# Zero fill of the expert slots: in parts during the scan, in place of at once in attention

## The edit

GpSimd's program of the scan now zeroes the tile. From step 1 on it issues, ahead of each step's own work, a tenth of the 88 copies (every tenth block from that step's number on), and after the last step the remaining tenth; then it waits for all copies before the stage ends. The GpSimd program of attention is gone, and with it attention's zero tile and its semaphores. The same blocks are written with the same zeros.

```diff
-def mixing_scan(kit, steps, half_decay, y_out):
+def mixing_scan(kit, steps, half_decay, y_out, xb, yb):
...
         pair_mask = sb("pair_mask", (P, 2, 2, P))
+        zero, blank, blank_out = sb("zero", (P, D)), sem("blank"), sem("blank_out")
...
         @block.gpsimd
         def _(pool):
+            nc.gpsimd.memset(zero[:], 0.0).then_inc(blank, 1)
+            blocks = [t[s:s + P, :] for t in (xb, yb) for s in range(0, t.shape[0], P)]
             pool.wait_ge(masks_in, 48)
+            pool.wait_ge(blank, 1)
             for n in range(NT):
+                for b in blocks[n::NT] if n else ():
+                    pool.dma_start(b, zero[:]).then_inc(blank_out, 16)
                 for d in two:
                     pool.wait_ge(pair_masked, n * 8 + 4 * d + 4)
...
                     pool.wait_ge(small_t_first[d], n + 1)
+            for b in blocks[0::NT]:
+                pool.dma_start(b, zero[:]).then_inc(blank_out, 16)
+            pool.wait_ge(blank_out, 16 * len(blocks))
...
-def attention(kit, p, y_all, xb, yb):
+def attention(kit, p, y_all):
...
-        zero = sb("zero", (P, D))
-        zeroed, zero_out = sem("zeroed"), sem("zero_out")
...
-        @block.gpsimd
-        def _(pool):
-
-            nc.gpsimd.memset(zero[:], 0.0).then_inc(zeroed, 1)
-            pool.wait_ge(zeroed, 1)
-            blocks = [xb[s:s + P, :] for s in range(0, xb.shape[0], P)] + [yb[s:s + P, :] for s in range(0, yb.shape[0], P)]
-            for b in blocks:
-                pool.dma_start(b, zero[:]).then_inc(zero_out, 16)
-            pool.wait_ge(zero_out, 16 * len(blocks))
```

More of the change, by code:

```diff
@@ L2386, in program @@
             mixing_inputs(kit, p, steps, half_decay, gate, bonus)
-            mixing_scan(kit, steps, half_decay, y_steps)
+            mixing_scan(kit, steps, half_decay, y_steps, xb, yb)
         mixing_out(kit, y_steps, gate, bonus, y_all)
-        attention(kit, p, y_all, xb, yb)
+        attention(kit, p, y_all)
         x = st.enter_context(nc.sbuf_tensor("x", [P, KD, N], F32))
```

## The program it belongs to

```python
for i in range(DEPTH):
    h_l, h_c = modulate(x, ...), modulate(ctx, ...)
    if i % 2 == 0:
        o_l, o_c = even_mixer(h_l, h_c, ...)   # rwkv7 scan | attention, then w_out
    else:
        o_l = fourier_mixer(h_l, w_out_fourier[j])
    x = x + g1 * o_l
    ...
    x = x + g2 * moe_ffn(...)

def moe_ffn(h, ...):
    ...
    slot_tok = jnp.full((n_blocks * MOE_BLOCK,), n_tok, jnp.int32).at[dest].set(tok_sorted.astype(jnp.int32))
    h_pad = jnp.concatenate([h, jnp.zeros((1, d), h.dtype)], axis=0)
    xb = h_pad[slot_tok].reshape(n_blocks, MOE_BLOCK, d)     # unused slots are zero rows
    yb = lax.map(lambda a: swiglu(a[0], w_gate[a[1]], w_up[a[1]], w_down[a[1]]), (xb, block_e))
    y_asg = yb.reshape(n_blocks * MOE_BLOCK, d)[dest] * w_sorted[:, None]
```

## Where the time went without the edit

| quantity | value |
|---|---|
| time, median of 3 (lowest to highest) | 4784.23 us (4781.06 to 4789.29) |
| profiled execution: its time, span | 4789.5 us, 4788.0 us |
| granted TensorE clock, mean | 0.838 |
| TensorE matmul busy | 3886.6 us (81%) |
| TensorE weight load busy | 2741.5 us (57%) |
| VectorE busy | 1487.6 us (31%) |
| ScalarE busy | 822.2 us (17%) |
| GpSimd busy | 382.6 us (8%) |
| DMA | 561.18 MB, mean 117 GB/s |
| software DMA queue (GpSimd's issues) | 175.66 MB, 9.7% of the 16 engines' span |

### Its profile

How to read it: one execution, slowest core, us unless ns; L and a number is a source line. 1 busy time by engine, 2 the same in 40 slices (tenths; PEclk the granted TensorE clock), 3 DMA queues, 4 the chain that set the end, 5 groups by cost and what they waited for, 6 DMA issues and landing times. The chain is left out here.

```text
span 4788.0 us, 82782 instructions
## 1 busy us (share of the span) xinstructions
PE 3886.6 (81%) x36294; PEld 2741.5 (57%) x36294; DVE 1487.6 (31%) x2979; ACT 822.2 (17%) x1295; POOL 382.6 (8%) x527
## 2 busy tenths in 40 slices
PE   4995446888888755888886879899997788899995
PEld 2882225766777632555554744677775463477774
DVE  2433454445444523444443321001101433011112
ACT  2113330111011114322321031100001202100001
POOL 0000000000000003000000002200001000300001
PEclk7997665777667767888987989999998899999997
DMA  5225771001000036400002210666663111376754
GB/s 201 76 78 192 233 226 72 30 34 51 29 29 32 10 103 239 190 1 1 2 0 80 65 55 32 231 214 222 217 214 138 44 35 54 133 273 232 247 194 178
DMA packets 278426, 561.18 MB, mean 117 GB/s; under 512 B 18496, under 2 KB 119504, under 8 KB 275296
## 3 DMA queue, kind: packets, MB, share of 16 engines
q1 hardware_dynamic: 230080, 380.77, 23.5%
q0 software_dynamic: 48032, 175.66, 9.7%
HBM read 409.15 MB, written 147.23 MB: 116 GB/s over the span
## 5 line engine op out<-in xcount | busy, mean ns | idle before, releaser
L2148 PEld LDWEIGHTS experts_ps<-experts_xt,experts_wg 128*128 128x128 f32 x2176 | 330.1, 195 | 29.9 <-issue 27.5
L2148 PE MATMUL experts_ps<-experts_xt,experts_wg 128*128 128x192 f32 (+2 forms) x2176 | 343.1, 317 | 4.1 <-ACT experts_xt L2221 2.1
L2148 PE MATMUL experts_ps<-experts_xt,experts_wu 128*128 128x192 f32 (+2 forms) x2176 | 330.9, 310 | 0.0
L2148 PEld LDWEIGHTS experts_ps<-experts_xt,experts_wu 128*128 128x128 f32 x2176 | 322.7, 190 | 0.0
L2177 PE MATMUL experts_ps<-experts_wd,experts_hid 128*128 128x512 f32 x512 | 251.4, 648 | 1.5 <-issue 1.5
L1398 PEld LDWEIGHTS at_ps<-at_v_tok,at_prob_t 128*128 128x128 f32 x1344 | 190.4, 224 | 97.8 <-DVE at_rot_sin L1532 56.4
L1398 PE MATMUL at_ps<-at_v_tok,at_prob_t 128*128 (+1 forms) x1344 | 197.5, 310 | 58.4 <-DVE at_rot_sin L1532 44.5
L1425 PE MATMUL at_ps<-at_nrm 96*128 96x512 f32 (+1 forms) x416 | 209.1, 646 | 3.4 <-DVE at_nrm L1535 3.4
L2268 DVE TENSOR_TENSOR experts_hid<-experts_act_g,experts_ps 128x384 f32<-128x384 f32 (+1 forms) x64 | 33.4, 521 | 549.3 <-PE experts_ps L2148 315.1
L1527 DVE COPY at_prob_t<-at_ps 128x512 f32<-128x512 f32 (+1 forms) x208 | 117.1, 586 | 279.5 <-PE at_ps L1393 278.0
L759 PE MATMUL ms_ps<-ms_data 64*128 64x256 f32 x640 | 143.7, 587 | 52.0 <-DVE ms_am L995 29.5
(11 more groups left out here) (367 smaller groups left out, 6574.8 us busy)
## 6 DMA issues: line engine op xcount, KB each, us to landing
experts_wg<-in_moe_gate SPq DMA_DIRECT2D x34, 2048.0 KB, 9.2
experts_wu<-in_moe_up SPq DMA_DIRECT2D x34, 2048.0 KB, 14.1
experts_wd<-in_moe_down SPq DMA_DIRECT2D x34, 2048.0 KB, 10.0
mi_mod_w<-in_mod_w POOLq DMA_DIRECT2D x16, 2048.0 KB, 10.1
steps<-mi_kinds SPq DMA_DIRECT2D x80, 320.0 KB, 4.6
ms_data<-steps SPq DMA_DIRECT2D x20, 1280.0 KB, 8.3
xb<-at_zero POOLq DMA_DIRECT2D x44, 512.0 KB, 21.6
yb<-at_zero POOLq DMA_DIRECT2D x44, 512.0 KB, 57.3
```

Of the source, the lines that this page charges most:

```text
L2148: mm = nc.tensor.matmul(to[:, f, 0:cols], w[:, k, at], xt[:, k, 0:cols], start=k == 0, stop=k == KD - 1)
```

## Measured

The edit cost 0.73% of the run time.

| | before | changed |
|---|---|---|
| time, median of 3 | 4784.23 us | 4820.4 us (4815.39 to 4823.31) |
| ratio | 1 | 1.0073, 95% interval 1.005 to 1.0096 |
| span of the profiled execution | 4788.0 us | 4818.9 us |
| granted clock, mean | 0.838 | 0.835 |

What follows compares the result with a forecast made beforehand. TensorE was taken to set attention's pace, with its instruction stream exposed in the scan. 4784 us before, plus 8 us for longer scan waits, minus 1 us gained in attention, gave 4791 us, range 4777 to 4815.

Steps and rivals of the forecast that it cites:

- The fill costs attention next to nothing, so its removal frees 0 to 2 us: Attention: nothing on the chain waits for the 46 MB fill; moving it frees at most 5, rather 0 to 2 us.
- 351 against 371 matmuls: Attention: matmuls in 100 us with the fill running against the next 100 us; difference taken as at most 5 us gain.
- GpSimd's issues fall in its idle time and make no mask late: Scan: 4.8 us of issues a step fall in GpSimd's idle time of up to 70.5 us; next mask not late.
- The last part delays no barrier: Scan's end: the last part of the copies starts about 100 us before the scan ends, so no barrier waits.
- TensorE's instruction stream is what is exposed: Scan: 1956 matmuls in 80 us, against 351 in 100 us in attention, leave TensorE's instruction supply exposed; 8 us loss.
- Its size, 8 us: Scan: ten parts each lengthen two or three TensorE issue waits, ten times 0.8, or 8 us lost.
- The 0.3 us: Scan: assumed lengthening of each of two or three TensorE issue waits per part of the copies.
- 34.6 us: Scan: TensorE's issue waits before the change, 19 pieces, cited as showing its instruction stream exposed.
- The clock was put at nothing on the losing side: Whole kernel: the sum has no clock loss; a somewhat better clock appears only in the faster case, 4777 us.

Runs made afterwards that it cites:

- one-row copies: Changed kernel with each of the 88 scan copies cut to one 4 KB row, full zero fill back in attention: 4789.81 us, 0.9991 of before.

## Review

### Why the prediction was wrong

The forecast was 4791 us, no measurable change likeliest; the kernel took 4820.4 us, 36 us over before. The main cause, by runs and trace: each part of the zero fill puts eight or nine copies of 512 KB in line at once, while TensorE works through its run of 32x32 products or comes up to it. In that run TensorE uses up its instructions as fast as they are fetched, in packets of 16 KB about 3.5 us apart. With the copies queued the next packet comes late, in the fourth part 7.8 us after the last, and TensorE stands still with all its operands ready. Over two profiles of each kernel the scan's mean length went from 1003.0 to 1037.2 us: 26.5 us of it is TensorE's idle time (193.5 to 220.0 us), 7.7 us its busy time at a lower granted clock.

Point by point:

- **The fill costs attention next to nothing, so its removal frees 0 to 2 us.** Right, and for the reason given. With the fill in attention its heads took 742.19 us, with it gone 741.75 us, with fill and one-row copies in the scan 741.60 us. The first profile of before, at 749.44 us, would have given 7.7 us to the change; its last 61 us of heads ran at a granted clock of 0.81, those of the changed kernel at 0.94, long after the copies were done. The 351 against 371 matmuls that were offered as an upper bound of 5 us were no effect of the fill: in the same two stretches of the heads the changed kernel, with no copies there, has 349 and 359, and a second profile of before, with all the copies in the first stretch, has 349 and 359 too.
- **GpSimd's issues fall in its idle time and make no mask late.** Right. With the issues left in the scan and their bytes taken out, the kernel took 0.9991 of the time before (0.9971 to 1.001). GpSimd waited 784.5 us for VectorE's masks there, and 793.0 us with the change.
- **The last part delays no barrier.** Right: its last issue is at 1642.3 us, a landing takes at most 11.4 us, and the scan's last store is issued at 1754.3 us.
- **TensorE's instruction stream is what is exposed.** The mechanism was right. **Its size, 8 us, is the step that failed.** It was put as two or three waits per part, each 0.3 us longer. What happened: in eight of the ten parts one wait, in one of them two, grew by 1.0 to 4.2 us, 23.4 us together. The 0.3 us rested on no row. Two readings were to be had from the kernel before. First, the forecast took TensorE's issue waits from one line of the program, 34.6 us; over all lines of the scan they are 134.9 us. The 40 longest of them, each over 2 us from the start of a matmul to the start of the next, end 2.2 to 3.3 us after the start of a packet of instructions. So in its small products TensorE already stood waiting for the next fetch, and what makes a fetch later there is paid in full. Second, what a fetch meets is what the DMA engines have to do at that moment and not their mean load: 0.21 in the changed scan, but 0.79 to 0.90 in three of its parts (763 to 777, 1043 to 1057 and 1439 to 1453 us).
- **The clock was put at nothing on the losing side.** With the change TensorE worked at the lower of its two levels for longer: of the scan, 584.5 and 597.4 us were at 1.2 GHz in the two profiles of before, 632.5 and 636.7 us in the two of the change, and 735.5 us with twice the bytes. The busy time of the same 22,656 matmuls went up by 7.7 us in the mean. How much of that the change caused is open: with one-row copies, which cost no time, it was 612.5 us at 1.2 GHz, and the matmuls took 815.3 us against 817.1 us with the change.

Three comparisons single out the cause. The same bytes in the same ten parts, issued some 60 us later in each step where TensorE does wide products: 0.9991 of the time before (0.9968 to 1.0014). The same bytes at the same place but one copy in flight at a time: 0.9999 (0.9968 to 1.0031). Twice the bytes in the same parts: 1.0187 (1.016 to 1.0215), packets of instructions mostly 7.0 to 7.8 us apart, and twenty gaps over 3.5 us where the change has four. So it takes both large copies issued at once and a stretch that lives on its instruction fetches.

What stays open is how the queued copies hold up the fetch. The Trainium skill, DMA: Bandwidth & Descriptors, section Queues, rings and completion order, says that each DMA engine goes round robin between the queues that it has work for, a packet at a time. No run here shows the order within one engine. What the packets' times show is that one copy in flight leaves the fetches about 3.5 to 4.5 us apart and a line of copies does not. But one copy at a time also lowers the load while a part runs: the DMA engines were 0.41 busy in the fourth part, against 0.90 with the line. Whether the number of copies queued or that load makes the fetch late, and at what place it is held up, was not tried.

### What to carry to other kernels

Idle DMA engines are not free room: ask what short transfer with a deadline runs beside, and TensorE's own instructions are one. Where the profile shows TensorE waiting for "issue" in a long unrolled stretch of small matmuls, keep bulk copies out of it, put them beside wide matmuls, or issue them one at a time; both of the latter cost nothing here that can be measured, though they gained nothing either, since work that already hides completely has nothing to give back. And before a stage's difference between two single profiles is explained, see how much the stage differs between two profiles of one kernel: here 12.9 us in the scan and 7.3 us in attention.

### What the runs showed of the hardware

- The scan's TensorE program is bound by its instruction fetch in part already before the change. In the run of small products it works off a block in less time than the next takes to come: 40 gaps over 2 us that are waits for issue, 101.2 us of the scan's 996.5 us, with packets of 16 KB about 3.5 us apart that take 1.0 us each (median).
- With a line of 512 KB copies queued the spacing goes to 7.8 us in the fourth part of the change, and mostly to 7.0 to 7.8 us with twice the bytes; with one such copy in flight, and the DMA engines 0.41 in place of 0.90 busy, it stays mostly at 3.5 to 4.5 us.
- 46 MB of copies beside attention's heads, at 0.93 of the DMA engines' time for 100 us, cost them nothing that can be measured: 742.19 us with, 741.75 us without, where two profiles of the kernel before differ by 7.3 us.
